# A decoder layer's expert stages: lower weight parts per whole block in two buffers, operand in token groups of 64, four PSUM banks

**Profiler page.** The page is one execution under the profiler, slowest core; times in us unless marked ns, Lnnn a source line. Parts: engine busy times, 40 slices in busy tenths (PEclk is TensorE's granted clock), DMA queues, the critical chain, the costliest instruction groups (busy, mean ns, idle before and its releaser), DMA issues.

```text
span 2132.2 us, 35702 instructions
## 1 busy us (share of the span) xinstructions
PE 2026.3 (95%) x13080; PEld 1827.2 (86%) x13080; DVE 1648.6 (77%) x2504; ACT 1112.8 (52%) x1561; POOL 635.6 (30%) x349
## 2 busy tenths in 40 slices
PE   6999999999999989999989998899999999999996
PEld 4999999999999989998888988899877777777775
DVE  6665566656666453899999999997788888888886
ACT  5555555555565444565555555555444554545443
POOL 1000000000000000178888888884122222222310
PEclk9999999999999999999999999999999999999998
DMA  5555555555445536589999999899889999999996
GB/s 190 178 173 187 187 163 168 181 185 179 148 158 176 179 128 227 197 296 306 303 301 301 310 306 294 287 334 358 338 346 361 377 373 369 369 375 377 364 369 210
DMA packets 137954, 566.40 MB, mean 266 GB/s; under 512 B 44272, under 2 KB 52592, under 8 KB 88432
## 3 DMA queue, kind: packets, MB, share of 16 engines
q1 hardware_dynamic: 87728, 415.82, 54.0%
q0 software_dynamic: 49792, 146.94, 21.2%
q10 hardware_dynamic: 384, 3.15, 0.4%
HBM read 547.24 MB, written 16.88 MB: 265 GB/s over the span
## 4 chain that ended last, share of the span: by engine, by line
PE 64%; DVE 12%; POOL 12%; issue 6%; DMA 3%; ACT 2%; DVEq 0%; SPq 0%; ACTq 0%
PE psum L708 21%; PE psum L499 11%; PE psum L504 11%; PE psum L500 11%; POOL gates L998 10%; DVE wlo L405 4%; PE psum L683 4%; PE psum L688 2%; POOL arena L993 2%; DVE arena L1317 2%; ACT whi L399 1%; DMA arena<-v_rows 1%; DVE arena L1330 1%; DVE arena L1364 0%; DMA raw<-u_cols 0%
## 5 line engine op out<-in xcount | busy, mean ns | idle before, releaser
L499 PE MATMUL psum<-xr,whi 128*128 128x256 f32 (+1 forms) x1920 | 487.2, 290 | 8.5 <-DVE xr L1184 8.5
L393 DVE TENSOR_TENSOR wlo<-raw,whi 128x1024 fp32r<-128x1024 f32 x242 | 295.1, 1223 | 237.5 <-PE psum L504 235.6
L500 PE MATMUL psum<-xr,whi 128*128 128x256 f32 (+1 forms) x1920 | 477.1, 284 | 0.0
L405 DVE TENSOR_TENSOR wlo<-raw,whi 128x1024 fp32r<-128x1024 f32 x340 | 412.9, 1220 | 71.7 <-ACT whi L399 51.0
L683 PE MATMUL psum<-xr,whi 128*128 128x384 f32 x2048 | 409.4, 341 | 1.7 <-DVE arena L1254 1.6
L708 PE MATMUL psum<-whi,xr 128*128 128x512 f32 x1536 | 395.7, 393 | 4.4 <-ACT xr L946 3.3
L499 PEld LDWEIGHTS psum<-xr,whi 128*128 128x128 f32 x1920 | 366.0, 191 | 11.1 <-issue 5.9
L500 PEld LDWEIGHTS psum<-xr,whi 128*128 128x128 f32 x1920 | 366.6, 191 | 1.0
L683 PEld LDWEIGHTS psum<-xr,whi 128*128 128x128 f32 x2048 | 350.1, 190 | 2.1 <-issue 1.8
L708 PEld LDWEIGHTS psum<-whi,xr 128*128 128x128 f32 x1536 | 288.8, 188 | 71.1 <-issue 3.5
L399 ACT ACTIVATE whi<-raw 128x2048 fp32r<-128x2048 f32 x169 | 322.5, 1908 | 20.1 <-DMA raw<-u_cols 17.8
(11 more groups left out here) (226 smaller groups left out, 1878.0 us busy)
## 6 DMA issues: line engine op xcount, KB each, us to landing
raw<-stream SPq DMA_DIRECT2D x244, 512.0 KB, 3.4
raw<-v_rows SPq DMA_DIRECT2D x85, 1024.0 KB
raw<-u_cols SPq DMA_DIRECT2D x84, 1024.0 KB
arena<-v_rows SPq DMA_DIRECT2D x43, 1024.0 KB, 7.2
arena<-u_cols SPq DMA_DIRECT2D x42, 1024.0 KB, 6.7
gates<-arena POOLq DMA_DIRECT2D x8, 1536.0 KB, 9.4
small<-gates SPq DMA_DIRECT2D x64, 192.0 KB, 7.6
arena<-x_t SPq DMA_DIRECT2D x4, 544.0 KB, 6.4
```

The costliest lines, as they stand in the source:

```text
L393: nc.vector.tensor_tensor(wlo[:, k % 2 * HALF:(k % 2 + 1) * HALF], raw[:, s * HALF:(s + 1) * HALF], f(whi[:, s * HALF:(s + 1) * HALF]), AL ...
L405: nc.vector.tensor_tensor(wlo[:, j * HALF:(j + 1) * HALF], slots[b % 3][:, half], f(whi[:, b % 2 * D:(b % 2 + 1) * D][:, half]), ALU.subtr ...
L499: mm(acc, w, hi[c], start=start and c == 0, stop=False)
L500: mm(acc, w, lo[c], start=False, stop=False)
```

**Old kernel.**

| | before |
|---|---|
| median of 3 runs | 2133.59 us (2131.75 to 2133.70) |
| the profiled execution: its time, its span | 2134.02 us, 2132.2 us |
| busy TensorE matmul / weight load | 2026.3 us (95%) / 1827.2 us (86%) |
| busy VectorE / ScalarE / GpSimd | 1648.6 (77%) / 1112.8 (52%) / 635.6 us (30%) |
| HBM read | 547.24 MB |
| lower parts in the expert stages (VectorE) | 340 + 170 subtracts of 1024 columns, 412.9 + 206.4 us |
| TensorE waits for them | 47.9 us first expert stage, 4.0 us second |

**Computes.**

```python
def peer(h, w_query, sub_keys, expert_u, expert_v):
    t = h.reshape(b * length, d)
    q = (t @ w_query).reshape(n_tok, PEER_HEADS, 2, PEER_HALF)
    s = jnp.einsum('thcd,hcnd->thcn', q, sub_keys).astype(jnp.float32)
    v1, i1 = lax.top_k(s[:, :, 0], PEER_TOPK)
    v2, i2 = lax.top_k(s[:, :, 1], PEER_TOPK)
    ...
    best, j = lax.top_k(cand, PEER_TOPK)
    ...
    gate = jax.nn.softmax(best, axis=-1)
    ...
        u_sel = expert_u[ec]
        a = jax.nn.gelu(jnp.einsum('cd,chkd->chk', tc, u_sel).astype(jnp.float32), approximate=False)
        w = (gc * a).astype(tc.dtype)
        return jnp.einsum('chk,chkd->cd', w, expert_v[ec])
```

**Patch.** The lower part of a block is made by one subtract of 2048 columns, into one of two whole buffers in turn: the old `wlo`, and a region inside the operand array `xr`. For that the operand is laid out in groups of 64 tokens (index order: part, group, k, token), so that the group of the last 64 tokens, which the dense stages don't read, is one free stretch for each part. TensorE reads the operand for the query products and the first expert stage in runs of 64 columns. Each block of the first expert stage has 16 upper, then 16 lower matmuls, in PSUM banks 2, 3, 5 and 7 in turn; in the second, the upper products of both halves come first and then the lower ones of both. VectorE adds up block n - 1 at the start of its turn n, then takes both steps, then makes the lower part of block n + 1. Semaphores count two for a block where they counted halves.

```diff
--- before.py
+++ after.py
@@ -310,6 +310,11 @@
         xhi, xlo = (xr[:, n * KC * L:(n + 1) * KC * L].rearrange("p (k t) -> p k t", k=KC) for n in range(2))
         yhi, ylo = (xr[:, n * KC * T:(n + 1) * KC * T].rearrange("p (k t) -> p k t", k=KC) for n in range(2))
 
+        z_all = xr[:, 0:2 * KC * T].rearrange("p (z g k t) -> p z k g t", z=2, g=T // TS, k=KC)
+        zhi, zlo = (z_all[:, z] for z in range(2))
+        z_sparse = xr[:, 0:2 * KC * T].rearrange("p (z g n) -> p z g n", z=2, g=T // TS)[:, :, TD // TS, :]
+        lows = [wlo.rearrange("p (z n) -> p z n", z=2), z_sparse]
+
         W_AT = (2 * KC * T, 0)
         Whi = [xr[:, a:a + TD] for a in W_AT]
         Wlo = [xr[:, a + TD:a + 2 * TD] for a in W_AT]
@@ -332,6 +337,7 @@
 
         h1_high, res, low_rows, h1_low = slots[2], got[0], got[1], slots[1]
         SCORES = ((6, 0), (2, 4))
+        U_BANKS = (2, 3, 5, 7)
 
         def f(ap):
             return ap.bitcast(F32)
@@ -398,12 +404,11 @@
             act.wait_ge(block_landed[b % 3], 16 * (b // 3 + (b % 3 == 2)))
             nc.scalar.activation(whi[:, b % 2 * D:(b % 2 + 1) * D], slots[b % 3], ACT.Copy).then_inc(hi_done, 2)
 
-        def lo_part(dve, k):
-            b, j = k // 2, k % 2
-            half = slice(j * HALF, (j + 1) * HALF)
-            dve.wait_ge(hi_done, 2 * F_U + k + 1)
-            nc.vector.tensor_tensor(wlo[:, j * HALF:(j + 1) * HALF], slots[b % 3][:, half],
-                                    f(whi[:, b % 2 * D:(b % 2 + 1) * D][:, half]), ALU.subtract).then_inc(lo_done, 1)
+        def lo_block(dve, b):
+            dve.wait_ge(hi_done, 2 * F_U + 2 * b + 2)
+            dve.wait_ge(half_done, 2 * F_U + 2 * b - 2)
+            halves = [t.rearrange("p (z n) -> p z n", z=2) for t in (slots[b % 3], f(whi[:, b % 2 * D:(b % 2 + 1) * D]))]
+            nc.vector.tensor_tensor(lows[b % 2], *halves, ALU.subtract).then_inc(lo_done, 2)
 
         @block.sync
         def _(sp):
@@ -447,20 +452,19 @@
 
             sp.wait_ge(x_rows_sb, 1)
             load_block(2)
-            for m in range(2 * (B_U + B_V - 3)):
-                if m % 2:
-                    sp.wait_ge(lo_done, 2 * F_U + m + 1)
-                    load_block(m // 2 + 3)
+            for n in range(B_U + B_V - 3):
+                sp.wait_ge(lo_done, 2 * F_U + 2 * n + 2)
+                load_block(n + 3)
                 for h in range(HEADS):
-                    if m == route_at(2 * h, 7) + 5:
+                    if n == (route_at(2 * h, 7) + 5) // 2:
                         move_picks(h)
-                if m == 2 * B_U - 12:
+                if n == B_U - 6:
                     sp.wait_ge(scattered[0], 16 * NSEL)
                     sp.wait_ge(scattered[1], 16 * ROWS)
-                    for n in range(2):
-                        load_gates(n)
-                c = m // 2 - B_U
-                if m % 4 == 1 and 0 <= c < B_V - 4:
+                    for p in range(2):
+                        load_gates(p)
+                c = n - B_U
+                if c % 2 == 0 and 0 <= c < B_V - 4:
                     sp.wait_ge(scaled, c + 2)
                     load_gates(c // 2 + 2)
 
@@ -652,6 +656,7 @@
             h1_to_rows(1, 6, 0, KC // 2)
             pe.wait_ge(rows_act, 1)
 
+            hi, lo = [zhi[:, k] for k in range(KC)], [zlo[:, k] for k in range(KC)]
             for q in range(2):
                 mul_block(2 * F_QUERY, 2 * q, F_QUERY + q + 1, bank(q, 0, T), hi, lo, None if q else 15)
             pe.wait_ge(rows_act, 2)
@@ -674,58 +679,59 @@
             pe.wait_ge(scores_dve, 1)
 
 
-            y = xr[:, 0:2 * KC * T].rearrange("p (z k t) -> p k z t", z=2, k=KC)
-
-            def expert_half(base, k, q, j):
-                s = k % 4
-                pe.wait_ge(hi_done, base + k + 1)
-                for c in range(8):
-                    mm(bank(2 + q, 0, 2 * TD), whi[:, s * HALF + c * P:s * HALF + (c + 1) * P], y[:, 8 * j + c, :, 0:TD],
-                       start=j == 0 and c == 0, stop=False)
-                pe.wait_ge(lo_done, base + k + 1)
-                s = k % 2
-                for c in range(8):
-                    last = mm(bank(2 + q, 0, TD), wlo[:, s * HALF + c * P:s * HALF + (c + 1) * P], y[:, 8 * j + c, 0, 0:TD],
-                              start=False, stop=j == 1 and c == 7)
-                last.then_inc(half_done, 1)
-
-            with pe.Fori(0, B_U // 2) as i:
-                for q in range(2):
-                    pe.wait_ge(bank_free, i * 2 + (F_U + q + 1))
-                    for j in range(2):
-                        expert_half(i * 4 + 2 * F_U, 2 * q + j, q, j)
-
-            def value_block(base, c, w_base, first):
-                pe.wait_ge(w_hi, w_base + c + 1)
+            def low(q, c):
+                return lows[q % 2][:, c // 8, c % 8 * P:(c % 8 + 1) * P]
+
+            def expert_block(base, b, q):
+                hi_w, at = whi[:, q % 2 * D:(q % 2 + 1) * D], U_BANKS[q]
+                pe.wait_ge(bank_free, base + b + 1 - (2 if b > 3 else 0))
+                pe.wait_ge(hi_done, base * 2 + 2 * b + 2)
+                for c in range(KC):
+                    mm(bank(at, 0, 2 * TD), hi_w[:, c * P:(c + 1) * P], z_all[:, :, c, 0:TD // TS, :], start=c == 0, stop=False)
+                pe.wait_ge(lo_done, base * 2 + 2 * b + 2)
+                for c in range(KC):
+                    last = mm(bank(at, 0, TD), low(q, c), zhi[:, c, 0:TD // TS, :], start=False, stop=c == KC - 1)
+                last.then_inc(half_done, 2)
+
+            for b in range(4):
+                expert_block(F_U, b, b)
+            with pe.Fori(0, B_U // 4 - 1) as i:
+                for q in range(4):
+                    expert_block(i * 4 + F_U, 4 + q, q)
+
+            def value_block(base, c, first):
+                q = c % 2
+                hi_w = whi[:, q * D:(q + 1) * D]
+
+                def part(b, j, at, weights, low_part, begin, end):
+                    for n in range(2):
+                        src = lows[q][:, j, n * 512:(n + 1) * 512] if low_part else hi_w[:, (2 * j + n) * 512:(2 * j + n + 1) * 512]
+                        last = mm(at[:, (b * 4 + j * 2 + n) * 512:(b * 4 + j * 2 + n + 1) * 512], weights, src,
+                                  start=begin, stop=end, skip_group_check=True)
+                    return last
+
+                pe.wait_ge(w_hi, base + c + 1)
+                pe.wait_ge(hi_done, base * 2 + 2 * F_V + 2 * c + 2)
+                part(0, 0, psum, Whi[q][:, 0:P], False, first, False)
+                if first:
+                    pe.wait_ge(bank_free, 2 + F_V)
+                part(0, 1, psum, Whi[q][:, 0:P], False, first, False)
+                pe.wait_ge(w_lo, base + c + 1)
                 for j in range(2):
-                    k = 2 * c + j
-                    s, s2 = k % 4, k % 2
-                    pe.wait_ge(hi_done, base + k + 1)
-                    if first and j:
-                        pe.wait_ge(bank_free, 2 + F_V)
-                    def part(b, at, weights, src, begin, end):
-                        for n in range(2):
-                            last = mm(at[:, (b * 4 + j * 2 + n) * 512:(b * 4 + j * 2 + n + 1) * 512], weights,
-                                      src[:, n * 512:(n + 1) * 512], start=begin, stop=end, skip_group_check=True)
-                        return last
-
-                    hi_w, lo_w = whi[:, s * HALF:(s + 1) * HALF], wlo[:, s2 * HALF:(s2 + 1) * HALF]
-                    part(0, psum, Whi[c % 2][:, 0:P], hi_w, first, False)
-                    pe.wait_ge(w_lo, w_base + c + 1)
-                    part(0, psum, Wlo[c % 2][:, 0:P], hi_w, False, False)
-                    part(1, psum, Wboth[c % 2], hi_w, first, False)
-                    pe.wait_ge(lo_done, base + k + 1)
-                    part(1, psum[0:TS, :], Whi[c % 2][:, P:TD], lo_w, False, True)
-                    last = part(0, psum, Whi[c % 2][:, 0:P], lo_w, False, True)
-                    last.then_inc(half_done, 1)
+                    part(0, j, psum, Wlo[q][:, 0:P], False, False, False)
+                    part(1, j, psum, Wboth[q], False, first, False)
+                pe.wait_ge(lo_done, base * 2 + 2 * F_V + 2 * c + 2)
+                for j in range(2):
+                    part(1, j, psum[0:TS, :], Whi[q][:, P:TD], True, False, True)
+                    part(0, j, psum, Whi[q][:, 0:P], True, False, True).then_inc(half_done, 1)
 
             pe.wait_ge(scores_sb, 1)
             pe.wait_ge(scores_dve, 2)
-            value_block(2 * F_V, 0, 0, True)
-            value_block(2 * F_V, 1, 0, False)
+            value_block(0, 0, True)
+            value_block(0, 1, False)
             with pe.Fori(0, B_V // 2 - 1) as i:
                 for q in range(2):
-                    value_block(i * 4 + 2 * F_V + 4, q, i * 2 + 2, False)
+                    value_block(i * 2, 2 + q, False)
 
 
         @block.scalar
@@ -872,7 +878,7 @@
```

(69 more changed lines are left out.)

**Predicted.** VectorE's lower parts and routing were taken to bound the first expert stage; 26 us there plus 3 in the second minus 1.4 at the end made 28, less 3 for DMA: 2109 us, 2092 to 2126 in 8 cases of 10.

**After the run.** Run time went up by 1.8%.

| | before | after |
|---|---|---|
| median | 2132.67 us (4 runs) | 2171.32 us (2166.82 to 2175.44, 4 runs) |
| ratio after / before | | 1.0181, 95% interval 1.0154 to 1.0208 |
| the profiled execution: its span | 2132.2 us | 2173.6 us |
| first expert stage (first matmul to first of the next stage) | 853.2 to 1516.7: 663.5 us | 852.9 to 1570.8: 717.9 us |
| second expert stage (to the end of its last matmul) | 598.0 us | 586.3 us |

All of the loss, 54.4 us, lies in the first expert stage. The second became 11.7 us shorter and the end 1.0 us.

A forecast was written before the change was run, and what follows sets the result against it.

The forecast's parts named there:

- VectorE's lower parts and routing set the pace for 450 us: First expert stage: VectorE, 94.6 to 95.2% busy from 1000 to 1400 us, sets 5.4 to 5.5 us a block against 4.75.
- A whole subtract saves 0.16 us a block: Lower part of a block: one 2048-wide subtract costs about 2.28 us instead of 2.44; VectorE needs 4.95 instead of 5.1.
- The second buffer lets TensorE ride over a heavy step: First expert stage: lower part needed only some 3 us into its block, so steps of 2.3 us no longer stop TensorE.
- 26 were forecast: First expert stage: 0.3 us less a block over some 85 blocks, 26 us gained.
- 5.05 forecast: First expert stage: a block takes about 5.05 us with VectorE near 98% busy.
- step 2: The saving from one whole subtract a block: about 2.28 us instead of 2.44.
- Perhaps 3 us in the second stage, 1.4 us lost at the end: Second stage's waits give perhaps 3 us; first half of rows free 4 instead of 10 matmuls before the last, 1.4 lost.
- DMA may take 3 us: DMA, already at 0.92 and 0.98, may take part of the gain; 3 us taken off.
- The strongest rival was runs of 64 columns, 20 ns a matmul: 384-column matmuls each 20 ns slower: 2048 lose 41 us, time about 2149 us; no own chance, slower overall 0.09.

**Why the prediction was wrong.**

The prediction was 2109 us, 2092 to 2126, faster; the kernel took 2171.32 us, 1.8% slower.

**The main cause.** The one subtract of 2048 columns lengthens GpSimd's indirect DMAs, and GpSimd set the pace. A scatter or gather that starts while VectorE runs an instruction with two SBUF inputs lasts until beyond that instruction's end (118 of 119 scatters by 1.42 us in the median, 49 of 49 gathers by 0.87). One instruction of 2.29 us in place of two of 1.22 us raised the scatter from 2.06 to 2.22 us in the mean (192 of them) and the gather from 1.36 to 1.98 us (64): 192 x 0.16 + 64 x 0.61 = 70 us more busy time, of which 54.4 us came out as a longer first expert stage (663.5 to 717.9 us), since the time in which GpSimd wasn't busy there fell by 15.5 us (181.6 to 166.1). The rows that VectorE needs for its row steps are gathered behind the scatters in GpSimd's order, so VectorE waited 70.9 us for them, and the next lower part stands behind them. With nothing but the subtract cut in two again, the kernel took 2140.29 us, 1.0015 (0.9992 to 1.0037) of the 2136.4 us of the kernel before, measured beside it; with the subtract as long as ever, but one of its inputs in the first stage in PSUM, it took 2100.94 us, 0.983 of before. With the subtract moved ahead of one of the steps, at full length, the loss stayed: 2174.34 us, 1.0176 of before.

The Trainium skill has the rule, in "SBUF — State Buffer", section "Who interferes with whom": a VectorE instruction with two SBUF inputs contends with a GpSimd instruction that reads SBUF, and the pair of ports is a lock held for the whole instruction. These runs agree: a scatter that starts under a long VectorE instruction takes 2.54 us in the mean, and 1.56 us when it starts under the same subtract with one input in PSUM, against 1.55 to 1.57 us under none. The same section reports a probe in which `tensor_tensor` didn't stall DMA; for these indirect DMAs, whose offsets lie in SBUF, it does.

Point by point:

1. *VectorE's lower parts and routing set the pace for 450 us.* This is the step that failed. VectorE was 94 to 97% busy from 1000 to 1400 us, and that was read as "the bound". In two of these windows GpSimd was busy 84.90 and 86.02 us of 100, in 46 operations each, with 0.3 us of issue in front of each: with 13.8 us of issue added, 98.7 and 99.8 us of 100 are full. Two engines bound the stage together, and the change unloaded one a little and loaded the other. The share of busy time hid it, since the issue isn't counted. The sum left GpSimd out altogether and so took the length of its operations as unchanged, without a reason; in its place the runs showed 70 us more work on an engine that had none to spare.

2. *A whole subtract saves 0.16 us a block.* This term was more than twice what it measured. The instruction is as long as forecast, 2.29 against 2 x 1.22 us, but VectorE's instructions overlap at their ends, and two subtracts back to back take 2.36 us together. In the kernel before:

```profile
1060.97 2.36 DVE L405 TENSOR_TENSOR wlo<-arena,whi 128x1024 fp32r<-128x1024 f32 x2
```

The saving is 0.07 us there, and VectorE's busy time fell by 14.8 us over all 255 blocks (1648.6 to 1633.8), 0.06 a block. With 0.07 us in place of 0.16, VectorE's part of a block is 5.03 us and not 4.95. Either way the saving was off the path once GpSimd bound.

3. *The second buffer lets TensorE ride over a heavy step.* It could not show while rows came late: TensorE's waits for the lower parts rose from 47.9 to 84.0 us, up to 7.1 us each, more than the 3 us of slack that the buffer was to give. With one input of the subtract in PSUM they fell to 35.0 us (19.7 + 15.3), the first stage took 640.9 us, 22.6 less than before (26 were forecast), and VectorE was 96 to 98% busy, a block in 5.13 us at 624 matmuls from 1000 to 1100 us (5.05 forecast; with the saving of 0.07 us from step 2, 5.03 / 0.98 is 5.13). So the sum of the prediction was about that of a kernel in which GpSimd doesn't bind. How much of this the second buffer gave isn't shown, as no run takes it out; with the subtract cut in two and the buffer kept, TensorE's waits were 59.7 us (30.8 + 28.9), no less than before.

4. *Perhaps 3 us in the second stage, 1.4 us lost at the end.* The second stage gained 11.7 us: TensorE's waits there (8.4 us) fell to 3.8, and the rate rose from 436 to 440 matmuls per 100 us. It isn't the one long subtract that raised it, as it is 441 from 1700 to 1900 us with the subtract cut in two again; which other part did wasn't tried. The end got 1.0 us shorter, not longer; it is led by a copy of the accumulator (8.5 us) and the additions behind it, not by when the first half of the rows is free.

5. *DMA may take 3 us.* It wasn't the limit: after the change its share in the first stage (1000 to 1500 us) fell to 0.81 to 0.88, as the blocks came more slowly, and in the run with an input from PSUM it was 0.92 to 0.96 while VectorE bound; leaving out the scatters lowered it to 0.80 to 0.85 and made that stage no shorter (640.5 us).

6. *The strongest rival was runs of 64 columns, 20 ns a matmul.* The matmuls of 384 columns took 347 ns in the mean against 341, 6 ns more, in a kernel whose granted clock fell to 0.88 to 0.96 (windows of 100 us) in this stage. With one input in PSUM and the same runs of 64 they took 337 ns at a clock of 0.98 to 1.00. So the runs of 64 cost nothing that can be seen; the 6 ns went where the clock was back. The way to "slower" that came true wasn't listed.

Which share of the loss the lower clock itself has wasn't tried apart. The trace has TensorE at the lower of its two levels (1.2 instead of 2.4 GHz) for 92 us of the first stage after the change and for 17 us before. TensorE was busy 18.7 us longer there with the same 4096 matmuls (611.5 to 630.2 us); as an estimate from these two rows, the clock itself made no more than that of the 54.4 us. It comes with TensorE's long waits, and went with them both with one input in PSUM and with the scatters left out (0.98 to 1.00).

Cutting the subtract in two brought the kernel back to before, not below it: GpSimd is still 86.5 to 86.9% busy from 1000 to 1400 us, scatters take 2.03 to 2.13 us, and with its issue it stays full. A gain, of some 36 us, came only with GpSimd out of the way: with one input in PSUM, or with its scatters left out (2099.96 us).

**What to carry to other kernels.**

Add an engine's issue gap to its busy time before calling another one the bound: 86% busy in operations of 2 us with 0.3 us between them is full. Before VectorE instructions are merged into longer ones, look at what GpSimd does meanwhile: if it issues indirect DMAs on the path, a long instruction with two SBUF inputs can cost it more than the merge saves (here 70 us of GpSimd for 15 us of VectorE). Here shorter instructions lessened it (2.10 us a scatter instead of 2.22), and an input from PSUM took it away (1.56). Read the saving of a merge from the time from one start to the next, not from the two durations (0.07 us instead of 0.15). Sorting one engine's durations by what another does at their start costs no run and finds such a conflict in the trace of the kernel before.

**What the runs showed of the hardware.**

- An indirect DMA on GpSimd takes 0.99 us (gather of a row) or 1.54 to 1.57 us (scatter of a column) by itself, and up to 3.1 and 3.66 us when it starts under a VectorE instruction of 2.29 us with two SBUF inputs. It then ends 0.87 us (gather) or 1.42 us (scatter) behind that instruction, in the median.
- The same VectorE subtract with one input in PSUM takes as long (2283 against 2288 ns), and beside it the gathers keep 1.00 us and the scatters 1.56 us.
- Two VectorE subtracts of 1024 columns and 1.22 us each take 2.36 us back to back; one of 2048 columns takes 2.29 us.
- TensorE's granted clock, over 100 us, was 0.88 after waits of several us (up to 7.1), and 0.98 to 1.00 where its waits were up to 2.2 us. In the kernel after, it was at the lower level, 1.2 GHz, for 3.4 to 10.2 us at a time.
